# Summing gathered v rows four at a time, with four u slots and eight v slots

**Trace summary.** One profiled execution on the slowest core, in us unless ns is written; L12 is line 12 of the kernel. 1 busy time (PEld: TensorE's weight loads), 2 busy tenths in 40 slices (PEclk: granted clock), 3 DMA queues, 4 the chain that ended last, 5 costly groups with the idle time before them and its releaser, 6 DMA issues.

```text
span 5130.2 us, 48540 instructions
## 1 busy us (share of the span) xinstructions
PE 3846.1 (75%) x15728; PEld 1758.9 (34%) x15728; DVE 2769.1 (54%) x7108; ACT 867.3 (17%) x1963; POOL 2831.9 (55%) x2575
## 2 busy tenths in 40 slices
PE   7768788879787687578668877668888858865555
PEld 4543335335332233134223422443353313321111
DVE  1136565565666556556455652375665655665652
ACT  1112111121221112122112110222111212210100
POOL 0005665555656656666555664045565576567775
PEclk8879898989898899899879989779899878987877
DMA  5749999999999999999999999279999999999998
GB/s 202 256 169 391 377 389 377 371 364 372 364 391 373 366 391 377 365 384 387 409 407 354 375 367 365 82 282 378 393 387 395 372 370 378 380 398 373 376 346 297
DMA packets 519163, 1814.71 MB, mean 354 GB/s; under 512 B 56960, under 2 KB 77696, under 8 KB 518656
## 3 DMA queue, kind: packets, MB, share of 16 engines
q0 software_dynamic: 368640, 1342.34, 68.4%
q1 hardware_dynamic: 132608, 456.17, 23.1%
q10 hardware_dynamic: 17664, 13.11, 0.8%
HBM read 1796.19 MB, written 15.20 MB: 353 GB/s over the span
## 4 chain that ended last, share of the span: by engine, by line
PE 34%; DMA 29%; issue 15%; POOL 10%; DVE 6%; ACT 3%; another core or an unknown queue 2%; SPq 1%; POOLq 0%; ACTq 0%; DVEq 0%
PE ps L683 31%; DMA vr<-in_v_tab,idxT 18%; DMA ur<-in_u_tab,idx 5%; POOL ur L645 5%; POOL vr L656 5%; PE ps L686 3%; DMA wring<-in_w_gb 2%; DVE ur L1609 2%; DMA wring<-in_w_mod 1%; ACT arena L1187 1%; DVE mx L1500 1%; ACT arena L1190 1%; DMA wring<-in_w_qkv 1%; DMA arena<-qts 1%
## 5 line engine op out<-in xcount | busy, mean ns | idle before, releaser
L656 POOL DMA_INDIRECT vr<-in_v_tab,idxT x1280 | 1424.3, 1113 | 1231.7 <-PE ps L683 567.1
L1609 DVE CUSTOM_DVE_ANT_0 ur<-ur,hn 128x1024 f32<-128x1024 f32 x1280 | 1561.3, 1220 | 985.6 <-DMA ur<-in_u_tab,idx 865.8
L683 PE MATMUL ps<-vr,spread 128*32 128x512 f32 x5120 | 1513.8, 723 | 739.9 <-DMA vr<-in_v_tab,idxT 595.5
L645 POOL DMA_INDIRECT ur<-in_u_tab,idx x1280 | 1404.0, 1097 | 1046.6 <-DVE idx L1692 495.6
L683 PE MATMUL ps<-wring,arena 128*128 128x512 f32 x2272 | 1081.9, 621 | 59.1 <-ACT arena L1099 22.6
L683 PEld LDWEIGHTS ps<-vr,spread 128*32 128x32 f32 x5120 | 303.3, 122 | 1623.5 <-issue 1588.9
L683 PEld LDWEIGHTS ps<-wring,arena 128*128 128x128 f32 x2272 | 430.1, 198 | 620.1 <-issue 543.9
L683 PE MATMUL ps<-wring,hT 128*128 128x256 f32 x1280 | 330.6, 404 | 20.5 <-DMA wring<-in_w_pq 20.2
L686 PE MATMUL ps<-ident,arena 128*128 128x128 f32 x976 | 177.3, 325 | 175.0 <-ACT arena L1190 95.4
L683 PEld LDWEIGHTS ps<-wring,hT 128*128 128x128 f32 x1280 | 245.5, 200 | 170.1 <-issue 132.4
L686 PEld LDWEIGHTS ps<-ident,arena 128*128 128x128 f32 x976 | 133.7, 164 | 263.4 <-ACT arena L1190 114.2
(11 more groups left out here) (168 smaller groups left out, 2758.2 us busy)
## 6 DMA issues: line engine op xcount, KB each, us to landing
wring<-in_w_gb SPq DMA_DIRECT2D x360, 512.0 KB
wring<-in_w_pq SPq DMA_DIRECT2D x160, 512.0 KB
wring<-in_w_mod SPq DMA_DIRECT2D x96, 512.0 KB
wring<-in_w_out SPq DMA_DIRECT2D x80, 512.0 KB
wring<-in_w_qkv SPq DMA_DIRECT2D x68, 512.0 KB
wring<-in_w_conv SPq DMA_DIRECT2D x60, 512.0 KB
ur<-in_u_tab,idx POOLq DMA_INDIRECT x1280
vr<-in_v_tab,idxT POOLq DMA_INDIRECT x1280
```

The source lines that it names most:

```text
L645: nc.gpsimd.indirect_dma_start(ur[:, row % UR, :], None, u_rows, bass.IndirectOffsetOnAxis(ap=idx[:, at:at + 1], axis=0)).then_inc(u_in[ro ...
L656: nc.gpsimd.indirect_dma_start(vr[:, row % VR, :], None, v_rows, bass.IndirectOffsetOnAxis(ap=idxT[:, pair % 3, i:i + 1], axis=0)).then_in ...
L683: return nc.tensor.matmul(o, lhsT, rhs, start=first, stop=last, skip_group_check=True)
L1609: v.tensor_tensor_reduce(u, u, hn[:], 1.0, 0.0, ALU.mult, ALU.add, dots[:, j % 2, k:k + 1]).then_inc(s["dots_done"], 1)
```

**Old kernel.**

| | before |
|---|---|
| median of 3 runs | 5139.72 us (5124.74 to 5143.01) |
| profiled execution | 5132.05 us, its span 5130.2 us |
| TensorE, VectorE, GpSimd, ScalarE busy | 75%, 54%, 55%, 17% of the span |
| DMA moved | 1814.71 MB, mean 354 GB/s |
| of it the gathers (queue q0) | 1342.34 MB, 68.4% of the engines' time |
| of it the weights (queue q1) | 456.17 MB, 23.1% |
| chain that ended last | TensorE 34%, DMA 29%, issue 15%, GpSimd 10%, VectorE 6% |

**Reference program.**

```python
def peer(h, w_pq, sub_keys, u_tab, v_tab):
    ...
    def blk(xb):                                   # 128 tokens
        q = (xb @ w_pq).reshape(PEER_BLOCK, PEER_HEADS, 2, half)
        s = jnp.einsum('thpd,hpnd->thpn', q, sub_keys).astype(jnp.float32)
        s1, i1 = lax.top_k(s[:, :, 0], PEER_TOPK)  # 16 of 128 keys, twice
        s2, i2 = lax.top_k(s[:, :, 1], PEER_TOPK)
        ...
        top, pos = lax.top_k(cand, PEER_TOPK)
        expert = jnp.take_along_axis(cand_idx, pos, axis=-1)
        g = jax.nn.softmax(top, axis=-1).astype(xb.dtype)
        u = jnp.take(u_tab, expert, axis=0)        # 8 heads x 16 rows of 1024 for each token
        v = jnp.take(v_tab, expert, axis=0)
        a = jax.nn.gelu(jnp.einsum('td,thkd->thk', xb, u), approximate=False) * g
        return jnp.einsum('thk,thkd->td', a, v)
```

**Change tried.**

`two_sums` becomes `four_sums`: TensorE waits for four v gathers and issues their matmuls for one half of the columns, one in each of the four column groups, and then for the other half. It is called at every fourth step in place of every second. The u slots go from six to four and the v slots from six to eight.

```diff
--- before.py
+++ after.py
@@ -38,7 +38,7 @@
 NK = 128
 EXPERTS = NK * NK
 PAIR = 2 * TOPK
-UR, VR = 6, 6
+UR, VR = 4, 8
 NS = 5
 LEAD = 3
 LAG = 2
@@ -964,7 +964,7 @@
                            ident[:].rearrange("p (i c) -> p c i", c=4)[:, c, :])
                 m.then_inc(s[name], 1)
 
-            def two_sums(row):
+            def four_sums(row):
 
                 pair = row // PAIR
                 n = row // P
@@ -973,10 +973,10 @@
                     w.wait_ge("f_read", n)
                     w.wait_ge("row_done", EARLY_ROWS)
                     w.wait_ge("pts_done", 8 * (n + 1))
-                for r in (row, row + 1):
+                for r in range(row, row + 4):
                     pe.wait_ge(v_in[r % VR], 16 * (r // VR + 1))
                 for half in range(2):
-                    for r in (row, row + 1):
+                    for r in range(row, row + 4):
                         at = r % PAIR
                         g, i8 = at % 4, at // 4
                         opens = r % P < 4
@@ -989,8 +989,8 @@
                 i, k = divmod(S, TOPK)
                 j, end = PH * FIRST[l] + i, PH * (FIRST[l] + COUNT[l])
                 row = S - BEHIND
-                if 0 <= row < P * COUNT[l] and row % 2 == 1:
-                    two_sums(P * FIRST[l] + row - 1)
+                if 0 <= row < P * COUNT[l] and row % 4 == 3:
+                    four_sums(P * FIRST[l] + row - 3)
                 if k == 1 and j % 2 == 0 and j < end:
                     w.wait_ge("idx_done", j + 2)
                     w.wait_ge("spread_done", j // 2 - 1)
```

**Predicted.** The prediction took DMA to bound the kernel where the change acts. From 5140 us it took off 25 for the v-only layer ends and added 85 for missing u slots: 5200 us, range 5070 to 5350.

**Effect.** Change in run time: +2.6%.

The change makes the kernel slower: 5265.63 us (median of 10 runs, 5251.78 to 5279.34) against 5131.59 us (10 runs, 5115.78 to 5164.66) of the kernel before. The ratio is 1.0259, with a 95% interval of 1.0236 to 1.0282, or 134 us.

A forecast was written before the change was run, and what follows sets the result against it.

The forecast's parts named there:

- DMA bounds the stage: Between 2000 and 2800 us: engines 0.99 busy at 386 GB/s, so a cheaper v sum gains only where DMA is not full.
- four column groups halve TensorE's time for the sums: In the v sums: four matmuls side by side take about half of 3.58 us, some 0.45 us less per row.
- the 570 us: TensorE time saved on v sums over 1280 rows, nearly all of it off the path.
- the v-only end of each layer gains 12 us: Last 130 us, only v rows gathered: 106 us at 366 GB/s; half of the 24 us gained in each layer.
- the equality in its own text: V side: six slots less a pair and eight less a group of four both leave four gathers in flight.
- missing u slots starve DMA: At GpSimd's 83 waits for dots: up to 7 us each, 600 us in all; a seventh counted, 85 us.
- minus 25 us: Gain summed over the v-only ends of the two layers, 12 us each.
- plus 85 us: Loss from two u slots fewer, an estimated seventh of 600 us; weight loads and queued gathers hide most.
- TensorE's earlier sums end the waits of v gathers for slots and make four u slots enough: Rival: 567 us of v-slot waits end, VectorE's gaps shorten, DMA stays full; about 5080 us; faster given 0.30.

**Why the direction was right and the size too small.**

The forecast was 5200 us, 60 us more than before, slower the likeliest; measured were 134 us more, 5265.63 against 5131.59, a ratio of 1.0259, inside the forecast range of 5070 to 5350 us.

**The main cause** is the two u slots that were taken away. With the changed kernel's sums and eight v slots held fixed, and a smaller key table to make room in SBUF, four u slots took 5228.4 us, five 5140.6 and six 5095.4; the original kernel took 5095.55 on the same chip. With only the slots changed and the sums still by pairs it took 5203.8 us. GpSimd issues u and v gathers in one order, and a u gather waits until VectorE's dot has freed its slot. VectorE makes the dots in program order among the next tile's attention steps, with gaps: 9.1 us between the starts of two dots in one place of the trace. The gaps themselves hardly changed (98 of over 7 us before, 91 after), but four slots do not always cover them: GpSimd's wait for dots grew from 311 us in 83 places to 963 us in 299, and the DMA engines, which are 0.98 busy in layer 0 before the change, stood idle for some 479 us of the run in place of 380.

**That DMA bounds the stage, so that cheaper sums gain nothing where it is full: borne out.** The sums on TensorE became 547 us cheaper in total (1513.8 to 966.8 us busy). With the sums of four, six u slots and eight v slots the kernel still took what the original took, a ratio of 0.9993 (0.9974 to 1.0013), with 0.99 of DMA busy in layer 0.

**That four column groups halve TensorE's time for the sums: right, and its size by luck.** The forecast read eight matmul records of the trace, 3.58 us long, as the sums of four rows. A row makes four records, so they are the sums of one pair, at or near the lower of the clock's two levels; at the higher a pair takes 1.91 us. A group of four takes 1.92 and 3.64 us at the two levels. Half of the 1513.8 us would have been 757 us. The total of 547 us is near the 570 us that were worked out only because the mix of levels shifted too: the median record took 592 ns before and 1057 ns after.

**That the v-only end of each layer gains 12 us: wrong.** The forecast took the last 130 us at 298 GB/s for this end. Its first 46 us still gather u rows and its last 20 us follow the last gather; from the last u gather to the last v gather it is 65.0 us before and 64.4 after, at 297 and 294 GB/s, and in layer 0 72.6 and 70.9 us. The forecast gave the low rate to TensorE's time, which fell from 43.0 to 27.5 us in the end of layer 1 and changed nothing. What goes with the rate is the number of gathers in flight: six slots less a pair and eight less a group of four both leave four when TensorE's wait ends. With pairs on eight slots, which leaves six, the same end took 53.6 us at 359 GB/s, in one run. The forecast had the equality in its own text, for the rest of the kernel, and did not apply it to the end.

**That missing u slots starve DMA: right in kind, and the term of the sum that was mis-sized.** It was put at 85 us, a seventh of 83 places times 7 us; it measured 133 us (5228.4 less 5095.4). The 83 places are those in which six slots were already too few. With four, GpSimd waits in 299 places, though VectorE's gaps are about as many as before; six slots had covered the others with no trace in the waits. What such a wait costs was not 7 us each: between six and four u slots, with the sums of four, GpSimd's wait for dots grew by 551 us (420 to 971) and the time by 133 us, a quarter. That gathers already queued and weight loads fill the rest was argued, not measured. So of the two terms of the sum, minus 25 us measured about nothing and plus 85 us measured 133 us.

**That TensorE's earlier sums end the waits of v gathers for slots and make four u slots enough (about 5080 us, given without a sum): did not happen.** Those waits did fall, from 567 to 80 us, and the time grew all the same. The sums were not what ended them: with the sums of four and six u slots 455 us of them were left, while with four u slots and the sums still by pairs 33 us were. GpSimd was held up at the u gathers instead. Nor need such waits cost time: beside the 455 us DMA was busy for 0.99 of layer 0.

**The lower clock is a consequence, not the cause.** The granted clock fell from 0.866 to 0.777 with the sums of four. TensorE was less busy, and its waits for v rows grew from 595.5 to 1053 us, in 207 places where there had been 260, so that each was longer; sums behind a long wait are seen at the lower level, as the 3.64 us after 5.37 us of waiting show. The Trainium skill, "TensorE: Matmul & The Clock Gate", "HAM oscillation — how this bites in real kernels", describes waits for DMA between bursts that bring the slow clock back, and the trace agrees. A lower clock could make the mixer's matmuls slower and the kernel with them; but at a clock of 0.786, with the sums of four and six u slots, the kernel took what it took before, and with only the slots changed it lost 2.4% at a clock of 0.866.

What stays open: whether the lower clock costs something that the shorter sums give back; whether six v slots would do for the sums of four; and whether pairs with six u and eight v slots would be faster than the kernel before, since pairs on eight v slots took over 10 us less at the end of each layer. The last needs room in SBUF for two slots more. None of these was run.

**What to carry to other kernels.**

Where, as here, one issuing engine feeds two rings of buffers in a fixed order and DMA is the bound, look for the gaps of each ring's consumer before moving slots from one ring to the other. Waits that the profile shows for the present number of slots do not count the gaps that these slots just cover, so they do not tell what taking slots away costs: 311 us of them became 963 us. And making an engine faster that waits for DMA bought nothing here; the u slots that were given up beside it cost 133 us.

**What was not expected of the hardware.**

Four column groups of 32 columns, float32 with 512 columns each, took the time of two, 1.92 against 1.91 us. Of the 547 us that this saved, most came back as waiting for v rows (595.5 to 1053 us), and the granted clock fell by a tenth, 0.866 to 0.777. At the lower level four rows took 3.64 us, 0.91 us each; at the higher a pair had taken 1.91 us, 0.96 us each. So where a sum went from the higher level to the lower with it, packing won next to nothing per row; over the whole run a row went from 1.18 to 0.76 us.
